# Half of the first modulation's slices as column products on TensorE, the rope angles made meanwhile on VectorE

**Profiler page.** One profiled execution on the slowest core, in us unless ns is written; L12 is line 12 of the kernel. 1 busy time (PEld: TensorE's weight loads), 2 busy tenths in 40 slices (PEclk: granted clock), 3 DMA queues, 4 the chain that ended last, 5 costly groups with the idle time before them and its releaser, 6 DMA issues.

```text
span 1557.9 us, 22395 instructions
## 1 busy us (share of the span) xinstructions
PE 1373.9 (88%) x8718; PEld 1217.8 (78%) x8718; DVE 1049.0 (67%) x1490; ACT 597.5 (38%) x800; POOL 2.9 (0%) x5
## 2 busy tenths in 40 slices
PE   4785789999896788999959995999997899999997
PEld 4763579999785657999959995899996776899996
DVE  6979787777787458655576697565558645475554
ACT  2433333333333333333335321433335553353332
POOL 0000000000000000000000000000000000000000
PEclk9977889999898888999979998999998999999999
DMA  9662628666376222655516430255552420445540
GB/s 360 247 220 86 212 102 320 261 254 234 119 285 256 95 89 93 238 182 192 179 67 211 163 109 28 109 216 188 188 189 91 153 82 28 162 178 187 188 162 28
DMA packets 45837, 262.89 MB, mean 169 GB/s; under 512 B 5189, under 2 KB 6853, under 8 KB 21062
## 3 DMA queue, kind: packets, MB, share of 16 engines
q1 hardware_dynamic: 32672, 216.88, 38.4%
q10 hardware_dynamic: 13098, 45.08, 8.2%
HBM read 260.89 MB, written 1.05 MB: 168 GB/s over the span
## 4 chain that ended last, share of the span: by engine, by line
PE 73%; DVE 17%; ACT 4%; issue 3%; DMA 2%; ACTq 0%; DVEq 0%; SPq 0%
PE banks L511 22%; PE banks L512 21%; PE banks L513 21%; DVE w_lo L1422 2%; DMA A<-ada_w 2%; DVE A L1442 2%; PE banks L718 2%; PE banks L964 1%; ACT w_hi L1003 1%; PE banks L829 1%; PE banks L675 1%; DVE mx L1712 1%; DVE hT_lo L1411 1%; ACT A L1019 1%; PE banks L621 1%
## 5 line engine op out<-in xcount | busy, mean ns | idle before, releaser
L1422 DVE TENSOR_TENSOR w_lo<-raw,w_hi 128x2048 fp32r<-128x2048 f32 x193 | 440.0, 2287 | 166.5 <-ACT w_hi L1003 163.8
L1003 ACT ACTIVATE w_hi<-raw 128x2048 fp32r<-128x2048 f32 x193 | 368.9, 1913 | 249.6 <-PE banks L513 216.1
L511 PE MATMUL banks<-hT_hi,w_hi 128*128 128x256 f32 x1432 | 414.2, 289 | 10.6 <-DVE hT_lo L1800 7.4
L512 PE MATMUL banks<-hT_lo,w_hi 128*128 128x256 f32 x1432 | 409.5, 286 | 0.0
L513 PE MATMUL banks<-hT_hi,w_lo 128*128 128x256 f32 x1432 | 409.3, 286 | 0.0
L511 PEld LDWEIGHTS banks<-hT_hi,w_hi 128*128 128x128 f32 x1432 | 279.6, 195 | 16.6 <-issue 9.9
L512 PEld LDWEIGHTS banks<-hT_lo,w_hi 128*128 128x128 f32 x1432 | 279.4, 195 | 3.6 <-issue 1.2
L513 PEld LDWEIGHTS banks<-hT_hi,w_lo 128*128 128x128 f32 x1432 | 279.0, 195 | 0.0
L511 PE MATMUL banks<-w_hi,R 128*128 128x512 f32 (+1 forms) x592 | 232.1, 392 | 1.3 <-DVE R L1411 1.3
L512 PE MATMUL banks<-w_lo,R 128*128 128x512 f32 (+1 forms) x592 | 230.9, 390 | 0.0
L513 PE MATMUL banks<-w_hi,R 128*128 128x512 f32 (+1 forms) x592 | 230.2, 389 | 0.0
(11 more groups left out here) (216 smaller groups left out, 1353.3 us busy)
## 6 DMA issues: line engine op xcount, KB each, us to landing
raw<-stream SPq DMA_DIRECT2D x193, 1024.0 KB, 4.8
A<-ada_w ACTq DMA_DIRECT2D x73, 512.0 KB, 5.3
A<-ada_w SPq DMA_DIRECT2D x16, 512.0 KB, 9.2
A<-ln_g ACTq DMA_DIRECT2D x4, 512.0 KB, 4.0
A<-ln_b ACTq DMA_DIRECT2D x4, 512.0 KB, 5.4
A<-ada_w SPq DMA_DIRECT2D x1, 1536.0 KB
A<-x_t SPq DMA_DIRECT2D x2, 512.0 KB, 12.3
X<-ada_w SPq DMA_DIRECT2D x1, 1024.0 KB
```

The source lines that it names most:

```text
L511: pe.matmul(o, lh, rh, start=start, stop=False, skip_group_check=True)
L512: pe.matmul(o, lh, rl, start=False, stop=False, skip_group_check=True)
L1003: act.activation(w_hi[:, s, :], raw[:, s, :], ACT.Copy).then_inc(hi_done, 1)
L1422: v.tensor_tensor(w_lo[:, s, :], raw[:, s, :], w_hi[:, s, :], ALU.subtract).then_inc(lo_done, 1)
```

**Starting point.**

| | before |
|---|---|
| median of 3 runs | 1563.4 us |
| the profiled execution | 1560.25 us, span 1557.9 us |
| TensorE busy | 1373.9 us (88%) |
| VectorE busy | 1049.0 us (67%) |
| ScalarE busy | 597.5 us (38%) |
| mean granted clock of TensorE | 0.937 |

**Reference program.**

```python
def ada_modulation(c, w, b):          # w is 1024 x 3072
    shift, scale, gate = split(silu(c) @ w + b, 3)

def first_block(x, c, positions, ...):
    cos, sin = rope_tables(positions)
    shift, scale, gate = ada_modulation(c, ada_w[0, 0], ada_b[0, 0])
    h = x * (1.0 + scale) + shift
    y = mixer_ab(h, cos, sin, ...)    # projections of h, rope, attention, index top-k
    x = layer_norm(ALPHA * x + gate * y, ...)
    shift, scale, gate = ada_modulation(c, ada_w[0, 1], ada_b[0, 1])
    ...                               # MLP, second mixer, MLP
    # then the second stack: a gated linear recurrence, MLP, latent attention, MLP
```

**Change tried.** The even slices of both parts (0, 2, 4, 6 and 0, 2, 4) stay with VectorE. The others go to TensorE as they are: each 128 x 128 block is the stationary operand, the column of `silu_c` the moving one, and the product is added to the bank's column. Of the last slice VectorE takes the first half of the columns, TensorE the second. The angles stand between VectorE's slices, and unit 0's low half stands before VectorE's last half slice; unit 0 is loaded before the last two slices. GpSimd clears the gate's row at the start. The copies of the constants, the gate slices and the loads of the next modulation stand at other steps.

```diff
+BY_VECTOR = ((0, 2, 4, 6), (0, 2, 4))
+BY_TENSOR = ((1, 3, 5, 7), (1, 3, 5, 6))
...
-            s = rest(1) + rest(2) + fills(AB, "N", "h", "plain", [two(cq)]) + [("norm2", cq, AB)]
+            s = rest(1) + [("consts",)] + rest(2) + fills(AB, "N", "h", "plain", [two(cq)]) + [("norm2", cq, AB)]
             s += fills(AB + 1, "N", "h", "plain", [two(A[:, AB_TOK:AB_TOK + 512])]) + rest(3)
-            s += [("angles",), ("gate_sum", 0, 0, 1, 5, 6)]
             s += fills(AB + 2, "T", "h", "rope", [AB_TMP])
-            s += [("turn2", cq, COL["ab_q"], "cq_ab", 0)] + rest(AB + 4)
+            s += [("turn2", cq, COL["ab_q"], "cq_ab", 0)] + rest(AB + 4) + [("gate_sum", 0, 2, 3, 4), ("begin", 1)]
             s += fills(AB + 3, "T", "h", "rope", [AB_TMP])
...
-            s += rope(4) + [("gate_sum", 4, 2)] + rest(AB + 5)
+            s += rope(4) + [("gate_sum", 3, 5, 6)] + rest(AB + 5)
...
-            s += [f[0]] + rope(6) + rest(AB + 6) + [("gate_sum", 5, 3), f[1]] + rope(12) + [("gate_sum", 6, 4), f[2]]
+            s += [f[0]] + rope(6) + rest(AB + 6) + [("gate_sum", 5, 0), f[1]] + rope(12) + [("gate_sum", 6, 1), f[2]]
...
-                if i >= START_BUFS:
-                    sp.wait_ge(ada_used, i - START_BUFS + 1)
                 part, k = i // KT, i % KT
+                if part:
+                    if k in BY_VECTOR[0]:
+                        sp.wait_ge(ada_used, BY_VECTOR[0].index(k) + 1)
+                    else:
+                        sp.wait_ge(tensor_used, BY_TENSOR[0].index(k) + 1)
...
-            for i in range(2 * KT):
+            for i in range(2 * KT - 2):
                 load_start(i)
             load(0, 0)
+            for i in range(2 * KT - 2, 2 * KT):
+                load_start(i)
...
+            pool.memset(gate_r, 0.0).then_inc(gate_zero, 1)
...
+                        def slices(part, k, cols):
+                            pe.wait_ge(ld_start[k], 16 * (part + 1))
+                            for j in cols:
+                                m = pe.matmul(B[3][:, KT * part + j:KT * part + j + 1], START_BUF(A, k)[:, P * j:P * j + P],
+                                              silu_c[:, k:k + 1], start=False, stop=False, skip_group_check=True)
+                            return m
+                        def sums(part, cols, used):
+                            pe.wait_ge(ada_used, used)
+                            for j in cols:
+                                m = pe.matmul(B[3][:, KT * part + j:KT * part + j + 1],
+                                              ada_acc[:, D * part + P * j:D * part + P * j + P], ones[:, 0:1], start=False,
+                                              stop=True, skip_group_check=True)
+                            return m
+                        pe.wait_ge(silu_ready, 1)
+                        for k in BY_TENSOR[0]:
+                            slices(0, k, range(KT)).then_inc(tensor_used, 1)
+                        sums(0, range(KT), 4)
+                        for k in BY_TENSOR[1]:
+                            slices(1, k, range(KT)).then_inc(tensor_used, 1)
+                        slices(1, KT - 1, range(4, KT))
+                        sums(1, range(4, KT), 7)
+                        m = sums(1, range(4), 8)
...
             hi(0, 0, 1)
+            act.wait_ge(ang_ready, 1)
+            for i, dst in enumerate((sinT, cosT)):
+                ins = act.activation(dst[:, :], arena(ANGLES + SEQ * (2 + i), SEQ), ACT.Sin)
+            ins.then_inc(trig_done, 1)
...
-                    if n["gates"] == 1:
-                        ada_begin(1)
...
+            for k in BY_VECTOR[0]:
+                ada(0, k, 0)
+            v.wait_ge(ld_pos, 32)
+            link(v.tensor_copy(cs, ang.bitcast(mybir.dt.int32)))
+            link(v.tensor_scalar(ang, cs, rc[:, 0:1], None, ALU.mult))
+            angle(0, 0.0)
+            for k in (0, 2):
+                ada(0, k, 1)
+            angle(1, 0.25)
+            v.wait_ge(ld_sink, 16)
+            mark(v.tensor_scalar(sink_n, sink_r[:, :], -1.0, None, ALU.mult))
+            r = arena(ANGLES + 2 * SEQ, SEQ)
+            v.tensor_scalar(r, r, rc[:, 1:2], None, ALU.mult).then_inc(ang_ready, 1)
+            ada(0, 4, 1)
+            low(0, 0)
+            ada(0, KT - 1, 1)
...
                         finish(0)
-                        low(0, 0)
...
-                        v.memset(gate_r, 0.0).then_inc(acc_zero, 1)
```

More of the change, by code:

```diff
@@ L168, in adas_before @@
         def adas_before(s_, k=0, part=0):
-            return (2 * KT + 3 * KT * (s_ - 1) if s_ else 0) + (3 if s_ else 2) * k + part
+            return (KT + 3 * KT * (s_ - 1) if s_ else 0) + 3 * k + part
         N = arena(SCR, TT, D)
@@ L220, in two_block_kernel @@
             "ld_fn"))
-        (consts_ready, bias_col, c_exp, ang_ready, trig_done, ada_used, gate_used, acc_zero, pool_zero, ada_col, col_ready, gate_ps, gate_read, turn_f,
+        (consts_ready, bias_col, silu_ready, tensor_used, gate_zero, c_exp, ang_ready, trig_done, ada_used, gate_used, acc_zero, pool_zero, ada_col, col_ready, gate_ps, gate_read, turn_f,
          turn_ps, roped, s_done, max_done, exp_done, t_done, pt_done, pv_done, o_done) = map(sem, (
-            "consts_ready", "bias_col", "c_exp", "ang_ready", "trig_done", "ada_used", "gate_used", "acc_zero", "pool_zero", "ada_col", "col_ready", "gate_ps",
+            "consts_ready", "bias_col", "silu_ready", "tensor_used", "gate_zero", "c_exp", "ang_ready", "trig_done", "ada_used", "gate_used", "acc_zero", "pool_zero", "ada_col", "col_ready", "gate_ps",
             "gate_read", "turn_f", "turn_ps", "roped", "s_done", "max_done", "exp_done", "t_done", "pt_done", "pv_done",
@@ L460, in _ @@
             load(2, 2)
-            sp.wait_ge(ada_used, adas_before(0, KT))
+            sp.wait_ge(ada_used, KT)
+            sp.wait_ge(tensor_used, KT)
             load(3, 3)
@@ L823, in _ @@
                         m.then_inc(bias_col, 1)
[L824 to L827, removed]
+                        def slices(part, k, cols):
[20 more added lines that the diff above has]
+                        m = sums(1, range(4), 8)
+                    for j in range(2 * KT if a[0] else 0):
+                        if j == 0:
                             pe.wait_ge(ada_used, adas_before(a[0], KT))
-                        m = pe.matmul(B[3][:, j:j + 1], ada_acc[:, P * j:P * j + P], ones[:, 0:1], start=a[0] > 0,
-                                      stop=True, skip_group_check=True)
+                        m = pe.matmul(B[3][:, j:j + 1], ada_acc[:, P * j:P * j + P], ones[:, 0:1], start=True, stop=True,
+                                      skip_group_check=True)
                     m.then_inc(ada_col, 1)
@@ L1041, in ada_begin @@
                     act.wait_ge(pool_zero, 1)
+                    act.wait_ge(gate_used, 3)
                 else:
-                    act.wait_ge(acc_zero, s)
+                    act.wait_ge(acc_zero, s - 1)
                 act.dma_start(ada_acc[0:1, :], ada_b[s:s + 1, :]).then_inc(ld_bias, 16)
@@ L1085, in _ @@
             act.activation(silu_c[:, :], vec[:, 0:KT], ACT.Exp, scale=-1.0).then_inc(c_exp, 1)
+            act.dma_start(A[:, ANGLES:ANGLES + SEQ].bitcast(mybir.dt.int32), pos.partition_broadcast(P)).then_inc(ld_pos, 16)
             act.dma_start(rc[:, :], rope_cols).then_inc(ld_pos, 16)
             act.dma_start(sink_r[:, :], sinks.partition_broadcast(P)).then_inc(ld_sink, 16)
-            act.dma_start(A[:, ANGLES:ANGLES + SEQ].bitcast(mybir.dt.int32), pos.partition_broadcast(P)).then_inc(ld_pos, 16)
+            act.wait_ge(gate_zero, 1)
+            act.dma_start(gate_r[0:1, :], ada_b[0:1, 2 * D:3 * D]).then_inc(ld_gate, 16)
             hi(0, 0, 1)
+            act.wait_ge(ang_ready, 1)
+            for i, dst in enumerate((sinT, cosT)):
+                ins = act.activation(dst[:, :], arena(ANGLES + SEQ * (2 + i), SEQ), ACT.Sin)
+            ins.then_inc(trig_done, 1)
             for step in STEPS:
@@ L1102, in _ @@
                         hi(u, u, 1)
-                    act.wait_ge(acc_zero, 1)
-                    act.dma_start(gate_r[0:1, :], ada_b[0:1, 2 * D:3 * D]).then_inc(ld_gate, 16)
-                    act.wait_ge(ld_sink, 16)
                     act.wait_ge(pair_ready, 4)
@@ L1108, in _ @@
                     act.dma_start(buf, ada_w[0, k0, :, 2 * D:3 * D]).then_inc(ld_gate, 16)
[L1109 to L1113, removed]
                 elif kind in ("gate", "gate0"):
@@ L1427, in ada @@
                 if s == 0:
+                    c = slice(D * part, D * part + (D if k < KT - 1 else D // 2))
+                    w = START_BUF(A, k)[:, 0:c.stop - c.start]
                     v.wait_ge(ld_start[k], 16 * (part + 1))
                     if k:
-                        v.wait_ge(ada_used, KT * part + k)
-                        v.scalar_tensor_tensor(out=ada_acc[:, c], in0=START_BUF(A, k), scalar=silu_c[:, k:k + 1],
```

(33 more changed lines are left out.)

**Predicted.** VectorE was taken to bound the kernel where the change acts, slice transfers the opening itself. About 6.5 us arriving at the gate plus 3.2 us at the next modulation gave 9.7 us, so 1553.7 us; predicted 1553.5, range 1548 to 1559.

**Effect.** Change in run time: +0.58%.

The kernel became slower: 1569.09 us (median of 7 runs, 1567.25 to 1571.79) against 1561.52 us (median of 7, 1557.95 to 1564.47) for the kernel before. The ratio is 1.0058, with a 95% interval of 1.0043 to 1.0072. The forecast was 1553.5 us.

The account below looks back on a forecast made before the run.

Parts of the forecast that it names:

- last to finish near 31.4 us: In the opening, VectorE was estimated to finish last, near 31.4 us, so the modulation columns come about when they came before.
- 16 column sums: Front end, 28.84 to 32.7 us: TensorE's sums after the last slice, of which the change leaves four or eight there.
- Unit 0's low half "leaves the path": At the front end, only this 2.28 us step leaves the path; ScalarE's first product then shows, so about 1.2 us gained.
- The angles: VectorE, 52.68 to 61.11 us: 8.4 us removed plus 0.9 us clear, less 3 to 5 us waiting for units 0 to 2.
- The wait for the next modulation's slices: Before the next modulation's products: VectorE's 7.20 us wait goes; unit 5's result then sets the gap, so 3.2 us gained.
- The warning on the other side: Strongest slower case: angles, ScalarE's wait and unit 0's load delay columns 5 us, earlier loads crowd gate weights: 1567 us.
- The hoped-for high clock for unit 0: After the opening: a column product phase leaving TensorE at its high clock for unit 0 would add 2 us.

**Why the prediction was wrong.**

**The main cause: the column products are too slow for TensorE's share, and they hold the modulation columns until 45.63 us instead of 32.45 us.** The forecast took the opening as bound by the transfers and by VectorE, estimated VectorE as the last to finish near 31.4 us, and gave TensorE's products no price. That is the step that failed. It had read the row of 3.57 us ahead of the columns as "16 column sums", but its 16 instructions were eight products: each float32 product is two instructions, 0.214 us apart, so a 512 KB slice takes 8 x 0.43, or 3.4 us, where VectorE takes 1.28 us for one. TensorE had 84 products in the path (68 of slices, 16 sums), 168 instructions: 168 x 0.214 = 36.0 us, just what lies between 9.6 and 45.6 us in the trace, without a gap. At 3.57 us for 16 they would, by my estimate, have taken 18.7 us, and TensorE could have kept pace with the slices. With half of the slices' products left out the columns came at 34.91 us and the kernel took 1559.66 us, a ratio of 1.0003 (0.9987 to 1.0018) to the kernel before in place of 1.0058 (1.0043 to 1.0072).

The Trainium skill, "FP8 and Floating Point Precision", section "TensorE Precision Notes", puts true FP32 at four passes through the array. The trace agrees for wide operands: the rope product of 512 columns is two instructions that last 0.88 us together, against 0.23 us from one rounded 512-column matmul to the next, nearly four times.

**Unit 0's low half "leaves the path", for 1.2 us: it did, and nothing came of it.** From the columns to unit 0's first product the kernel before takes 3.84 us (32.45 to 36.29) and the changed one 3.84 us (45.63 to 49.47). VectorE's first split of the modulated tile does start 1.0 us sooner after the columns, now right behind ScalarE's first two copies, but it takes 1.44 us where it took 0.48 us. First the kernel before, then the changed one:

```profile
32.73 2.28 DVE L1422 TENSOR_TENSOR w_lo<-raw,w_hi 128x2048 fp32r<-128x2048 f32 x1
34.94 0.48 DVE L1410 CAST hT_hi<-A 128x512 fp32r<-128x512 f32 x1
```

```profile
47.15 1.44 DVE L1437 CAST hT_hi<-A 128x512 fp32r<-128x512 f32 x1 [1.16 <-ACT A L1134]
```

Ahead of the last slice the low half costs time whenever VectorE ends last. With the step order alone, all slices on VectorE and the angles at their old place, the columns came at 37.01 us and the kernel took 1565.84 us, ratio 1.0050 (1.0024 to 1.0076). The order is a cost of its own, and the forecast had it as a gain.

**The angles: the removal was right, the wait behind it was mis-sized.** The forecast took 8.4 us of angles and 0.9 us of clear off VectorE and gave 3 to 5 us back to a wait for TensorE's units 0 to 2. The measured wait is 10.41 us in the changed kernel, and 9.50 us with half the products, so it is not made by the late columns. TensorE's part of it is 3.75 us, as forecast. The rest the forecast put at nothing: 3.22 us in which ScalarE waits for unit 6's load, which takes from 57.89 to 72.6 us behind 4 MB of gate slices, and some 3.4 us of ScalarE's copy, unit 6's high half and the copies that VectorE needs. Before, the angles and four gate slices (5.2 us) filled this stretch; now the gate slices come behind it too. With the load issued ahead of the gate slices the wait is still 7.07 us. Issued so, with half the products, the kernel went from 1559.66 to 1556.01 us. So with half of TensorE's products on the slices the kernel was level with the kernel before, not 9.7 us faster, and this wait is part of the reason.

**The wait for the next modulation's slices: right in size, but only where TensorE keeps its high clock.** The forecast was that 3.2 of the 7.20 us count, because unit 5's result sets the pace then. From the end of the fifth rope step to the first index step the kernel before takes 11.6 us (92.7 to 104.27), and with half the products 8.6 us (95.0 to 103.58), 3.0 us less. In the changed kernel itself it is 10.2 us (105.66 to 115.83), and with the step order alone 11.4 us, no gain. The difference is the granted clock of the matmuls behind the gate (it stands behind POOL). The first row is the kernel before, the others are the changed kernel:

```profile
92.70:98.50 5.80, 5.80 (x50) 5.78 (x49) 0.02 (x1) 1.28 (x3) 0.00 (x0) 1.00 0.98 341
```

```profile
106.40:108.30 1.90, 1.90 (x11) 1.90 (x11) 1.88 (x2) 1.26 (x2) 0.00 (x0) 0.53 0.58 104
108.30:113.00 4.70, 4.70 (x41) 4.70 (x40) 1.20 (x2) 0.00 (x0) 0.00 (x0) 1.00 0.52 211
```

In the changed kernel the matmuls of 256 columns follow each other in 0.21 us up to 108.3 us, the 1.2 GHz level, and in 0.12 us behind it; in the kernel before, and with half the products, it is 0.12 us all along. The gate's four products ahead of them take 2.72 us there and 1.99 us before. The other runs fall in with this: with unit 6's load first, at the high level, the stretch takes 8.6 us, and with that and half the products, at the low one, 10.1 us. What makes the clock fall stays open: just before, TensorE was busy for 3.19 of 5.40 us in the changed kernel (101.0 to 106.4, granted clock 0.85) and for 3.09 of 5.30 us with unit 6's load first (98.0 to 103.3), where it stayed at 1.00.

**The warning on the other side came near the measured time for the wrong reason.** It had 1567 us, from columns 5 us late through the angles, ScalarE's wait for them and unit 0's load, and from gate slices crowded by the earlier loads. ScalarE was through with sine and cosine at 31.53 us, 14.5 us before it could go on. Of its other parts, unit 0's load ahead of the last two slices made VectorE wait 2.05 us where all slices were on VectorE, but in the changed kernel no link of the chain from 2.71 us to the columns is a transfer. There was crowding, though the other way round: the gate slices held up unit 6's load.

**The hoped-for high clock for unit 0: wrong.** Behind 36 us of products unit 0 began at 49.47 us with a matmul of 256 columns every 0.213 us, the 1.2 GHz level, and went over to one every 0.12 us at 53.45 us.

**What to carry to other kernels.**

Count the products in the code against the count in the row before taking a price from it, and take the price at the level of the clock where the work will run: here both were needed to see that a float32 matrix-vector slice costs TensorE 3.4 us and VectorE 1.28 us. Before work is called off the path or on it, measure from the event that releases the stage to the first instruction of the next: it was 3.84 us with and without the low half, so there was nothing to gain. When a chain of VectorE is shortened, look for what had been hidden behind it, here ScalarE's work behind TensorE's result and a load behind 4 MB of gate slices, and move the load in the same step.

**What the runs showed of the hardware that was not expected.**

- 36 us of TensorE work without a gap did not raise its clock. The column products followed each other every 0.214 us from 9.6 to 45.6 us. The same instruction at the end of the first block, right behind dense matmuls, takes half: 32 of them in 3.63 us, 0.11 us each. Both stretches in the changed kernel, with TensorE's busy time and instructions first and the granted clock behind POOL:

```profile
9.60:45.60 36.00, 35.99 (x169) 35.91 (x168) 17.55 (x31) 3.92 (x4) 0.00 (x0) 1.00 0.88 344
...
216.10:219.70 3.60, 3.60 (x34) 3.56 (x34) 0.24 (x2) 1.24 (x1) 0.00 (x0) 1.00 0.02 5
```

  The granted clock reads 1.00 in both, so in the opening the spacing tells the level and the column does not. A bf16 matmul of 512 columns behind each product (a pair every 0.67 us) did not raise the level either, over some 45 us: unit 0's matmuls still began 0.21 us apart. The Trainium skill, "TensorE: Matmul & The Clock Gate", section "What's actually happening", says that the default state is throttled and that activity releases the throttle. Unit 0's matmuls bear this out (4.0 us after their start in the changed kernel); the column products don't, and the measurement decides.
- VectorE's first split of the modulated tile, a cast of 128 x 512, takes 1.44 us where the three behind it take 0.42 us, in the changed kernel, with half the products and with the order alone. Before, where the low half ran first, it took 0.48 us. An idle VectorE alone does not make it: behind the 10.41 us wait the same cast took 0.43 us. No run here shows the reason.
